# First attention of a two-layer transformer step: transposes in pairs, value matmuls in groups of six, last output panel in halves, and two more tiles ahead of modulation chunk four in the opening

**Profile.** How to read it: one execution, slowest core, us unless ns; L and a number is a source line. 1 busy time by engine, 2 the same in 40 slices (tenths; PEclk the granted TensorE clock), 3 DMA queues, 4 the chain that set the end, 5 groups by cost and what they waited for, 6 DMA issues and landing times. The chain is left out here.

```text
span 1561.6 us, 21883 instructions
## 1 busy us (share of the span) xinstructions
PE 1538.1 (98%) x8869; PEld 1460.4 (94%) x8869; DVE 1079.4 (69%) x1735; ACT 663.5 (42%) x1012; POOL 17.0 (1%) x25
## 2 busy tenths in 40 slices
PE   8999999999999999999999999999999999999998
PEld 5999999978779999999999999998997799999998
DVE  4887887787686688786668787876568866434332
ACT  4433332254585633333363333325357755333321
POOL 0000000000021000000000000000000000000000
PEclk9999999999999999999999999999999999999999
DMA  9665566533223456555454655653231033333333
GB/s 392 227 238 219 201 228 217 191 131 116 87 68 122 149 202 229 199 199 181 167 185 176 228 209 206 238 184 127 79 114 55 1 108 135 111 133 129 99 130 115
DMA packets 51108, 254.73 MB, mean 163 GB/s; under 512 B 6464, under 2 KB 8640, under 8 KB 35520
## 3 DMA queue, kind: packets, MB, share of 16 engines
q1 hardware_dynamic: 48320, 250.11, 44.6%
q10 hardware_dynamic: 2688, 3.22, 0.6%
HBM read 250.54 MB, written 2.77 MB: 162 GB/s over the span
## 5 line engine op out<-in xcount | busy, mean ns | idle before, releaser
L1139 DVE TENSOR_TENSOR w_lo<-w_raw,w_hi 128x2048 fp32r<-128x2048 f32 (+3 forms) x186 | 371.3, 1997 | 237.7 <-ACT w_hi L633 236.9
L1874 PE MATMUL ps<-hx_hi,w_hi 128*128 128x384 f32 (+1 forms) x1440 | 488.7, 339 | 2.0 <-DVE w_lo L1139 1.7
L1875 PE MATMUL ps<-hx_lo,w_hi 128*128 128x384 f32 (+1 forms) x1440 | 486.8, 338 | 0.0
L1876 PE MATMUL ps<-hx_hi,w_lo 128*128 128x384 f32 (+1 forms) x1440 | 486.3, 338 | 0.0
L633 ACT ACTIVATE w_hi<-w_raw 128x2048 fp32r<-128x2048 f32 (+3 forms) x186 | 312.4, 1680 | 401.6 <-DMA w_raw<-in_w_out 214.9
L1874 PEld LDWEIGHTS ps<-hx_hi,w_hi 128*128 128x128 f32 x1440 | 271.8, 189 | 6.3 <-DVE w_lo L1139 2.6
L1875 PEld LDWEIGHTS ps<-hx_lo,w_hi 128*128 128x128 f32 x1440 | 271.2, 188 | 0.0
L1876 PEld LDWEIGHTS ps<-hx_hi,w_lo 128*128 128x128 f32 x1440 | 271.0, 188 | 0.0
L1875 PE MATMUL ps<-g_lo,w_hi 128*128 128x384 f32 x704 | 236.6, 336 | 0.0
L1876 PE MATMUL ps<-g_hi,w_lo 128*128 128x384 f32 x704 | 236.6, 336 | 0.0
L1874 PE MATMUL ps<-g_hi,w_hi 128*128 128x384 f32 x704 | 236.5, 336 | 0.0
(11 more groups left out here) (265 smaller groups left out, 1433.9 us busy)
## 6 DMA issues: line engine op xcount, KB each, us to landing
w_raw<-in_w_in SPq DMA_DIRECT2D x88, 1024.0 KB, 4.8
wm<-in_w_mod SPq DMA_DIRECT2D x128, 512.0 KB, 5.8
w_raw<-in_w_out SPq DMA_DIRECT2D x64, 704.0 KB, 4.1
w_raw<-in_w_qkv SPq DMA_DIRECT2D x12, 1024.0 KB, 4.9
wm_first<-in_w_mod_first SPq DMA_DIRECT2D x8, 1024.0 KB, 20.1
w_raw<-in_w_o SPq DMA_DIRECT2D x8, 1024.0 KB, 4.8
w_raw<-in_w_qup SPq DMA_DIRECT2D x8, 576.0 KB, 3.7
w_raw<-in_w_down SPq DMA_DIRECT2D x4, 1024.0 KB, 4.9
```

The lines of the kernel that those rows point to most:

```text
L1139: nc.vector.tensor_tensor(w_lo[:, slot, 0:width], w_raw[:, slot, 0:width], w_hi[:, slot, 0:width].bitcast(F32), ALU.subtract).then_inc(w_l ...
L1874: nc.tensor.matmul(out, l_hi, r_hi, start=first, stop=False)
L1875: nc.tensor.matmul(out, l_hi, r_lo, start=False, stop=False)
L1876: return nc.tensor.matmul(out, l_lo, r_hi, start=False, stop=last)
```

**Old kernel.**

| | before |
|---|---|
| time, median of 3 runs | 1557.86 us (1555.95 to 1560.04) |
| profiled execution | 1563.42 us, span 1561.6 us |
| TensorE (PE) busy | 1538.1 us, 98% |
| VectorE (DVE) busy | 1079.4 us, 69% |
| ScalarE (ACT) busy | 663.5 us, 42% |
| granted TensorE clock, whole span | 0.996 |
| granted TensorE clock, 480 to 500 us and 500 to 520 us | 0.94 and 0.98 |

**Reference program.**

```python
def diff_attention(q, k, v, lam, scale):
    k1, k2 = k[..., 0, :], k[..., 1, :]

    def block(qb):
        a1 = softmax_f32(jnp.einsum('bqhd,bkhd->bhqk', qb[..., 0, :], k1), scale)
        a2 = softmax_f32(jnp.einsum('bqhd,bkhd->bhqk', qb[..., 1, :], k2), scale)
        a = a1 - lam * a2
        return jnp.einsum('bhqk,bkhv->bqhv', a.astype(v.dtype), v)
...
def diff_qkv(h, w_qkv, q_g, k_g):
    q, k, v = jnp.split(h @ w_qkv, 3, axis=-1)      # q and k are then RMS-normed per head
...
def diff_out(o, lam_init, subln_g, w_o):
    o = rms_norm(o, subln_g) * (1.0 - lam_init)
    return o.reshape(B, L, DIFF_HEADS * DIFF_VD) @ w_o
...
def modulate(x, g, shift, scale):
    return rms_norm(x, g) * (1.0 + scale) + shift
...
def macaron_layer(x, mod, norm_g, w_in, w_out, mixer):
    m = [mod[:, :, i] for i in range(N_MOD)]
    x = x + m[2] * (0.5 * swiglu(modulate(x, norm_g[0], m[0], m[1]), w_in[0], w_out[0]))
    out, aux = mixer(modulate(x, norm_g[1], m[3], m[4]))
    x = x + m[5] * out
    x = x + m[8] * (0.5 * swiglu(modulate(x, norm_g[2], m[6], m[7]), w_in[1], w_out[1]))
    return x, aux
```

**Change tried.** In the opening, TensorE multiplies tiles 0, 1 and 2 of panel 0 before modulation chunk four (k = 3), where it had tile 0 alone. Behind chunk four come tiles 0 and 1 of panel 1, and the later tiles follow one another in a new order; ScalarE and VectorE make the third slice of activations ahead of the split of panel 1. In the projections the head transposes come two groups at a time, every second step, and ScalarE squares the last heads before it empties the transpose ahead of their root. The value projection that was set into the attention loop in 16 pieces of three matmuls has 8 pieces of six, and some pieces of the output projection change places. The last output panel of layer 0 is split and multiplied in two halves, with a semaphore of its own for the first. The number of matmuls stays the same. Context lines are thinned out below.

```diff
@@ -293,6 +293,7 @@
...
         half_hi = sem("half_hi")
+        half_lo = sem("half_lo")
         blk_tmp = sem("blk_tmp")
@@ -479,9 +480,9 @@
...
-        SIDE_TURNS = {3: {0: 0, 1: 1, 2: 2, 3: 3, 4: 4, 5: 5, 6: 6, 7: 10}, 4: {0: 7, 1: 8, 2: 9, 6: 11, 7: 12}}
-
-        TURN_SEQ = tuple(t for side in SIDE_TURNS.values() for t in side.values()) + (13,)
+        SIDE_TURNS = {3: {1: (0, 1), 3: (2, 3), 5: (4, 5), 7: (6, 10)}, 4: {1: (7, 8), 3: (9,), 6: (11,), 7: (12, 13)}}
+
+        TURN_SEQ = tuple(t for side in SIDE_TURNS.values() for turns in side.values() for t in turns)
@@ -635,7 +636,7 @@
...
-            def high_half(n, i, half):
+            def high_half(n, half):
@@ -721,8 +722,8 @@
...
                 normed(1)
+                normed(2)
                 high(1)
-                normed(2)
                 for k in range(3, KD):
@@ -790,7 +791,7 @@
...
                     if j == 2 * KD - 1 and f in (0, 2):
-                        high_half(base + j + 2, f // 2, 0)
+                        high_half(base + j + 2, 0)
                     if j % 2 and f < 3:
@@ -798,16 +799,18 @@
...
                 elif f < 3:
-                    high_half(base + 2 * KD + 1, f // 2, 1)
+                    high_half(base + 2 * KD + 1, 1)
...
                 for j in range(4):
-                    if 0 < j < 3:
+                    if 0 < j < 3 and (l or j == 2):
                         high(base + j + 2)
                     for k in (2 * j, 2 * j + 1):
+                        if l == 0 and j == 1:
+                            high_half(base + 3, k - 2)
                         squares(RES_BASE["wo", l], k)
@@ -828,13 +831,16 @@
...
-                def head_roots(c):
+                def head_squares(c):
...
                     nc.scalar.activation(sq3[:], ps[:, b0:b0 + 3, :], ACT.Square).then_inc(sq_done, 1)
+
+                def head_roots(c):
+
                     act.wait_ge(red_done, c + 1)
@@ -872,39 +878,43 @@
...
                     high_of("qkv", 0, 2 * c + 3)
+                    head_squares(c)
                     head_roots(c)
...
                 high_of("qkv", 0, 8)
-                for i in range(2, 7):
+                for i in range(2, 6):
                     evac_turn(i)
                 high_of("qkv", 0, 9)
+                evac_turn(6)
+                head_squares(3)
+                evac_turn(7)
                 head_roots(3)
...
                 nc.scalar.activation(lame[:], lams[:], ACT.Exp).then_inc(lam_exp, 1)
-                for i in range(7, 10):
+                for i in range(8, 11):
                     evac_turn(i)
                 high_of("qkv", 0, 10)
-                evac_turn(10)
                 act.wait_ge(heads_ready, 4)
...
                 evac_turn(11)
-                evac_turn(12)
                 act.wait_ge(panel_used, base + 10)
...
                     values_of(0, blk, blk)
+                evac_turn(12)
+                evac_turn(13)
                 high_of("qkv", 0, 11)
-                evac_turn(13)
                 act.wait_ge(k_out, 16)
...
                 for u in range(U + 3):
-                    if u == 2:
+                    if u == 0:
+                        high_of("wo", 0, 0)
+                    elif u == 2:
                         act.wait_ge(v_block, 1)
                         values_of(1, 0, V_BANK[0])
-                        high_of("wo", 0, 0)
                     elif u == 6:
@@ -914,7 +924,7 @@
...
                         act.dma_start(o["new_v"], v_all[:, 3, :]).then_inc(out_done, 16)
-                    elif u == 11:
+                    elif u == 10:
                         high_of("wo", 0, 2)
@@ -1150,10 +1160,9 @@
...
                     v.wait_ge(half_hi, i + 1)
-                ins = nc.vector.tensor_tensor(w_lo[:, slot, cols], w_raw[:, slot, cols],
-                                              w_hi[:, slot, cols].bitcast(F32), ALU.subtract)
-                if half:
-                    ins.then_inc(w_lo_done, 1)
+                nc.vector.tensor_tensor(w_lo[:, slot, cols], w_raw[:, slot, cols],
+                                        w_hi[:, slot, cols].bitcast(F32), ALU.subtract).then_inc(
+                                            w_lo_done if half else half_lo, 1)
@@ -1271,8 +1280,8 @@
...
                 context(0, 2, 0)
+                h_low(0, 2)
                 low(1)
-                h_low(0, 2)
                 for k in range(3, KD):
@@ -1328,7 +1337,7 @@
...
                     if k == 3:
-                        low_half(PHASE[norms[n]][0] + 1, i, 1)
+                        low_half(PHASE[norms[n]][0] + 1, 2 * i, 1)
                     if k == 7:
@@ -1447,7 +1456,7 @@
...
                 elif after:
-                    low_half(base + 2 * KD + 1, f // 2, 0)
+                    low_half(base + 2 * KD + 1, f, 0)
@@ -1455,7 +1464,21 @@
...
                 shift_columns(late, *after)
-                for j in range(4):
+                if l == 0:
+                    v.wait_ge(panel_used, base + 1)
+                    update(0, WO_BANK[0][0])
+                    update(1, WO_BANK[0][0] + 1)
+                    xg_low(late, 0)
+                    v.wait_ge(panel_used, base + 2)
+                    update(2, WO_BANK[0][1])
+                    add_square(rb, 1)
+                    xg_low(late, 1)
+                    update(3, WO_BANK[0][1] + 1)
+                    low_half(base + 3, 1, 0)
+                    add_square(rb, 2)
+                    xg_low(late, 2)
+                    low_half(base + 3, 1, 1)
+                for j in range(0 if l else 2, 4):
                     for b in range(2):
@@ -1601,12 +1624,13 @@
...
                         out_copy(u - 1)
-                    if u == 5:
+                    if u == 4:
                         low_of("wo", 0, 0)
-                    elif u == 10:
+                    elif u == 9:
                         low_of("wo", 0, 1)
+                    elif u == 15:
+                        low_of("wo", 0, 2)
                 out_low(DIFF_HEADS - 2)
-                low_of("wo", 0, 2)
                 out_low(DIFF_HEADS - 1)
@@ -2011,15 +2035,15 @@
...
                     mod_columns(2)
-                    tiles(0, 0)
+                    for k in range(3):
+                        tiles(0, k)
                     for k in range(3, KD):
                         mod_rows(k)
-                        tiles(0, k - 2)
+                        tiles(1, k - 3 if k == 3 else k - 2)
                         mod_columns(k)
-                        tiles(1, k - 3)
-                    for k in (KD - 2, KD - 1):
-                        tiles(0, k)
-                        tiles(1, k - 1)
+                        tiles(1 if k == 3 else 0, 1 if k == 3 else k - 1)
+                    tiles(1, KD - 2)
+                    tiles(0, KD - 1)
                     tiles(1, KD - 1)
@@ -2065,7 +2089,10 @@
...
                     n = base + j
-                    pe.wait_ge(w_lo_done, n + 1)
+                    if layer == 0 and j == 3:
+                        pe.wait_ge(half_lo, 2)
+                    else:
+                        pe.wait_ge(w_lo_done, n + 1)
                     if j >= 2 and (layer or j == 3):
@@ -2078,6 +2105,8 @@
...
                         for b in range(2):
+                            if b:
+                                pe.wait_ge(w_lo_done, n + 1)
                             for k in range(KD):
@@ -2108,8 +2137,9 @@
...
                         mm.then_inc(panel_used, 1)
-                    if beside is not None and kh * per + kk in beside:
-                        turn_heads(beside[kh * per + kk])
+                    if beside is not None:
+                        for t in beside.get(kh * per + kk, ()):
+                            turn_heads(t)
                 return mm
@@ -2200,22 +2230,22 @@
...
-                    blk, kh = V_PARTS[i // 4]
-                    kk = i % 4
+                    blk, kh = V_PARTS[i // 2]
                     n = base + 10 + kh
-                    k = 4 * kh + kk
-                    if kk == 0:
+                    if i % 2 == 0:
                         pe.wait_ge(w_lo_done, n + 1)
-                        if i < 8:
+                        if i < 4:
                             pe.wait_ge(proj_free, 4)
...
                     cols = slice(blk * P, (blk + 1) * P)
-                    mm = mm3(ps[:, V_BANK[blk], :], h_hi[:, k, cols], h_lo[:, k, cols], *w_tile(n % SLOTS, kk, ROW),
-                             k == 0, k == KD - 1)
-                    if i in (15, 23):
+                    for kk in (2 * (i % 2), 2 * (i % 2) + 1):
+                        k = 4 * kh + kk
+                        mm = mm3(ps[:, V_BANK[blk], :], h_hi[:, k, cols], h_lo[:, k, cols],
+                                 *w_tile(n % SLOTS, kk, ROW), k == 0, k == KD - 1)
+                    if i in (7, 11):
                         mm.then_inc(panel_used, 1)
-                    elif i in (11, 19):
```

(20 more changed lines are left out.)

**After the run.** Run time stayed within half a per cent, down by 0.28%.

| | before | after |
|---|---|---|
| time, median of 20 runs each | 1558.28 us (1555.95 to 1561.87) | 1554.25 us (1553.60 to 1556.56) |
| ratio | | 0.9972, 95% interval 0.9966 to 0.9978 |
| profiled execution | 1563.42 us, span 1561.6 us | 1554.78 us, span 1553.0 us |
| TensorE busy | 1538.1 us | 1533.8 us |

The change is worth 4.0 us by the medians and 0.28% by the ratio: faster, but less than half of the 9 us forecast, and outside the range (1544.5 to 1554.0). The two profiled executions differ by 8.6 us. The one of before took 5 us more than the median of its kernel, and TensorE's clock fell three times in it; the one of after took 0.5 us more than its median.

A forecast was written before the change was run, and what follows sets the result against it. TensorE, busy for 98% of the span, was taken to bound the kernel. Gains of 3 + 1.8 + 1.8 + 1 + 3.6 = 11 us, less 2 for new waits in the loop, gave 1549.0 us, range 1544.5 to 1554.0.

The forecast's parts named there:

- the opening: Start of the kernel: tiles fill 2.1 us of TensorE's idle time, less a 1.3 us wait, plus 2.4 for clock: 3 us.
- fewer insertions: Changes between kinds of matmul on TensorE: some 18 fewer, at an estimated 0.1 us each, give 1.8 us.
- The clock in the opening: Chunk four's matmuls at the start: about 2.4 us gained if TensorE's clock stays up.
- The wait for ScalarE in the projections: Projections: squaring the last heads earlier lets the transpose be emptied before their root, so the wait of 1.76 us goes.
- Waits in the loop: Attention loop: about 2.3 us of small waits stand, of which 1 us was counted as gained.
- The margin of 2 us: Attention loop: 2 us taken off the sum for new waits, as ScalarE is busy for 17.3 of 20 us.
- The last output panel: Output panel: the first half is ready earlier, so the 2.21 us wait and about 1.4 us of clock go: 3.6 us.

**Why the prediction was wrong: the opening was booked as a gain and is none, and fewer insertions save almost nothing.**

The change made the kernel 4.0 us faster (1558.28 to 1554.25 us, ratio 0.9972), where 9 us were forecast. Two waits of TensorE that it removes, and the fall of the clock behind one of them, are the cause of the gain. The step that failed is the opening, forecast at 3 us and worth nothing in the median; with it fell 1.8 us for fewer insertions, of which some 0.2 are there. Each part was also timed alone against the kernel before. The ratios were 1.0004 for the opening, 0.9986 for the last output panel in halves, 0.9987 for the transposes in pairs with the lost wait, and 0.9996 for the attention loop. Their product is 0.9973, the measured 0.9972, so the parts add up, though each has an interval of 1.6 to 2 us to either side.

**The opening (forecast 3 us, wrong).** TensorE had idled for modulation chunk four, and two tiles of panel 0, 2.1 us of work, now fill that time. The prediction took off 1.3 us for a new wait, added 2.4 us for the clock, and stopped there. Alone, the new opening measured 1559.36 us against 1558.06 us (ratio 1.0004, 0.9994 to 1.0014). In executions whose granted clock was 1.000 it was 2.6 us slower, and the full change with the old opening put back was 2.0 us faster than the full change. The mechanism can be read in the traces. The wait for panel 1, whose split comes later, was foreseen at 1.3 us and measured 1.31. What was not asked is what the two tiles were needed for later. Between chunk four and the columns of chunk eight TensorE runs nine tiles in either order, and with the wait for panel 1 this takes 18.5 us instead of 17.1. Panel 2's low part is ready only 6.4 us behind those columns, as its split waits for the slice made from them, and TensorE must bridge that time with the tiles it has left. The old order had six left, 6.3 us of work, and met panel 2 without a wait. The new one has four, 4.2 us, and waits 1.18 us for it. The two tiles set ahead were taken from the reserve behind chunk eight.

With the new opening alone TensorE is 1.6 us late at the next norm's first sum of squares (309.65 instead of 308.05 us), which grows to 2.1 us at the first projection (314.14 instead of 312.01 us). In the norm it waits 0.89 us instead of 0.36 us for the last square. What that square needs from VectorE comes late, as VectorE first splits the projection's first panel, at 305.4 us instead of 303.3, and ScalarE ahead of it waited for the load of that panel. The load was issued 1.6 us later and took 0.5 us longer; why it took longer is open. In the full change the lag is 1.25 us at the sum of squares, the wait 1.26 us, and the first projection starts at 314.17 us.

Nor does the idle time that was to be filled stand still: in six profiles with the old opening it was 0.71 to 3.11 us, as the weights of chunk four arrived earlier or later. Tiles 1 and 2 hold TensorE for 2.7 us (21.26 to 23.97 us), so where the weights come early the new order makes chunk four late. With the clock up, the old opening brought the first projection at 310.76 to 312.02 us in four profiles, the new one at 314.14 and 314.17.

**The clock in the opening (forecast 2.4 of those 3 us, booked in full).** The profile showed chunk four's matmuls at 1.93 us instead of 1.07, 1.2 GHz instead of 2.4. That profile was one execution, 5 us above the median of its kernel. The cost itself was about right: from chunk four to chunk eight it took 17.6 us (24.15 to 41.77), and 15.0 us (23.86 to 38.81) in a second profile of the same kernel, where the clock stayed up. But the clock fell in the opening in only two of six profiles. Two of these profiles, of kernels with the same opening, had practically the same idle time, and the clock stayed up after 3.10 us and fell after 3.11 us. The Trainium skill says in "TensorE: Matmul & The Clock Gate", section "What's actually happening", that the block which gates the clock watches how busy TensorE has been over a stretch that runs free of the kernel's start. The runs agree, as those two idle times show. What the new opening does give is steadiness. It keeps TensorE busy until chunk four, and neither of the two profiles with it showed a fall there. The times spread over 3.0 us after the whole change and over 2.6 us with the new opening alone; with the old opening they spread over 4.7 to 8.2 us in every group of executions, the smallest in the five of the kernel with all other parts of the change.

**The wait for ScalarE in the projections (forecast 1.8 us, right).** The wait of 1.76 us went. With the pairs of transposes alone the stretch from the first projection to the first scores took 93.13 us instead of 95.11, and the kernel 1557.02 us against 1558.06 (ratio 0.9987, 0.9976 to 0.9998).

**Fewer insertions (forecast 1.8 us, wrong).** The first matmul behind transposes does take 0.48 us where others take 0.39. But two groups of four transposes cost 0.88 us apart and 0.87 us together. In the loop, TensorE needs 0.59 us from the value matmuls to the next value piece, whose first matmul then steps 0.08 us longer, and 0.66 us from the value matmuls straight to the next transposes. The sum is the same to 0.01 us. The loop's changes alone measured 1558.36 us against 1558.23 (ratio 0.9996, 0.9983 to 1.0009), and the way from the first projection to the last transpose of the loop was 0.3 us shorter.

**Waits in the loop (forecast 1 us gained, 2 us taken off as a margin, both wrong).** They moved: 2.3 us before, 2.1 us with the new loop. The margin of 2 us for new waits was not needed, and it did not stand for the place where new waits came, the opening.

**The last output panel (forecast 3.6 us, right in the stage).** VectorE had finished the whole panel's low part 2.21 us after TensorE wanted it; the first half is now ready 2.3 us early. With the halves alone the stage took 25.17 us instead of 28.54, 3.4 us less: 2.0 us are the wait, and 1.35 us the clock (forecast 1.4), as the same stage took 27.19 us in an execution with the wait and the full clock. The clock had fallen there in four of five profiles with the panel in one piece. In the run with the halves alone it fell once later, the lead was down to 2.3 us at 784 us, and the kernel measured 1556.20 us against 1558.06 (ratio 0.9986, 0.9973 to 0.9998).

The books of two profiled executions, with spans of 1556.8 us before and 1553.0 us after: 2.2 us later at the first projection, then 2.2 us gained up to the last transpose of the loop (by the lost wait above all), and 3.6 us from there to the next norm. That makes 3.6 of the 3.8 us between the spans. The sum of 11 us had been read in a profile 5 us slower than the median, but, less 2 us, it was taken off the median. Against that profile the change did bring 8.6 us, part of it by the luck of which execution was profiled.

**What to carry to other kernels.**

Filling an idle stretch gains only if the engine isn't met by a later wait that the fill brings nearer: ask how long the next operand takes after its own trigger and how much work is left to bridge it. Compare the profiled execution's own time with the median before booking what its clock did, and take a second profile if they differ by more than the effect. Price an insertion by the steps from start to start around the whole sequence, not by the length of the one slow matmul behind it.

**What the runs showed of the hardware.**

The fall of the clock is a matter of the execution as well as of the idle time. Ahead of the last output panel a wait of 2.05 to 2.22 us was followed by a granted clock of 0.93 over 484 to 510 us in both profiles of before, in that of the pairs alone and in that of the loop alone, and by 1.00 in that of the opening alone, at the same wait. Ahead of chunk four it stayed at 1.00 over 20 to 40 us after idle times of up to 3.10 us in four profiles, and was 0.83 after 2.88 and 3.11 us in two. In the run with the halves alone the wait at the panel was gone, and the clock fell within 2 us behind a single wait of 0.51 us at the next norm, in matmuls of one column and those after them. Chunk four itself started between 22.6 and 24.3 us from one execution to the next.
